# A four-layer hybrid decoder on 8 cores: output products of the recurrence issued right behind the state's product, and another order of the opening copies

### What is the reference?

```python
for layer in range(4):
    h = rmsnorm(x, norm_w[layer])
    x = x + (even_layer if layer % 2 == 0 else odd_layer)(h, ...)
y = rmsnorm(x, final_norm_w)

def even_layer(h, conv_hist, shift_prev, wkv_state, ...):
    proj = h @ w_in                       # 1024 -> 4224 columns
    # mixer A: short convolution with gates; mixer B: token shift, then
    # r, decay, k, v, kk, a for 8 heads of 64, then
    y, new_wkv = wkv7_scan(r, decay, k, v, kk, a, wkv_state)
    ...                                   # group norm, bonus, SiLU gate
    return concatenate([y_a, y_b]) @ w_out, ...

def wkv7_scan(r, decay, k, v, kk, a, S0):
    def step(S, inp):
        r_t, w_t, k_t, v_t, kk_t, a_t = inp
        sa = einsum('bhij,bhj->bhi', S, -kk_t)
        S = (S * w_t[:, :, None, :] + sa[..., None] * (kk_t * a_t)[:, :, None, :]
             + v_t[..., None] * k_t[:, :, None, :])
        return S, einsum('bhij,bhj->bhi', S, r_t)
    ...

def token_shift(q, prev, mu):             # prev: the state "sshift" of a sample
    prev_seq = concatenate([prev[:, None], q[:, :-1]], axis=1)
    return q + mu * (prev_seq - q), q[:, -1]
```

### Which lines change?

In a chunk whose output bank is already known to be free (every chunk but the first of a group of four, and the very first of the kernel's groups), the planner lays `cy` right behind `ch`, and the generator hands back control once, at the end of `ch`. Before, `cy` was laid when `vh` was over, just ahead of the next chunk's `cx`. The first chunk of the other groups keeps the order of before. In layer 0 the set-up of the even layer is laid once the first norm is planned, and the two copies of the samples' states are issued ahead of the second tile's input and no longer behind it.

```diff
 def gen_lora(P, L, items):
-    yield from until(P, lambda: L == 0 or P.past.get(("ends", L - 1), 0) == 5)
+    yield from until(P, lambda: P.did("hT", 0, 0) if L == 0 else P.past.get(("ends", L - 1), 0) == 5)
     P.step("even", L=L)
     P.past["even", L] = P.since
...
         yield P.step("vu", P.since, yheld=P.same.get("Y", []), **kw)
         P.same["Y"] = [("Yc", it["L"], it["pg"], it["tb"] * 8 + h * 4 + c)]
-        yield P.step("ch", P.since, **kw)
+        st = P.step("ch", P.since, **kw)
+        if c or not w["nth"]:
+            P.step("cy", P.since, **kw)
+            P.chaining = not lastc
+        yield st
         yield P.step("vh", P.since, **kw)
         if c == 0 and w["nth"]:
             yield from until(P, lambda: P.did("e0", w["nth"] - 1))
-        P.step("cy", P.since, **kw)
-        P.chaining = not lastc
-        yield P.called
+            P.step("cy", P.since, **kw)
+            P.chaining = not lastc
+            yield P.called
...
+    P.step("evenload", L=0)
     P.step("xload", L=-1, tb=1)
-    P.step("evenload", L=0)
```

### What did one profiled run look like?

The page is one execution under the profiler, slowest core; times in us unless marked ns, Lnnn a source line. Parts: engine busy times, 40 slices in busy tenths (PEclk is TensorE's granted clock), DMA queues, the critical chain, the costliest instruction groups (busy, mean ns, idle before and its releaser), DMA issues.

```text
span 2213.5 us, 63982 instructions; the slowest of 8 cores (2203.5 to 2213.5 us)
## 1 busy us (share of the span) xinstructions
PE 1870.0 (84%) x23334; PEld 1112.5 (50%) x23334; DVE 1360.4 (61%) x2669; ACT 1243.6 (56%) x2569; POOL 409.4 (18%) x514
## 2 busy tenths in 40 slices
PE   3788888878888797899989788878888889888998
PEld 1344556645545554444444455565545565444444
DVE  1576575556656645766665767745567674576666
ACT  3666676645576635562256666564567663556323
POOL 0023233223213200000002323213213230000000
PEclk8899999888999899999999999988899999999999
DMA  8120000110101246342261100021101123533306
GB/s 189 48 40 2 17 3 17 32 39 31 21 2 21 41 152 165 92 110 49 84 201 39 21 3 2 3 50 34 38 11 22 21 41 135 153 109 99 67 23 228
DMA packets 66740, 135.87 MB, mean 61 GB/s; under 512 B 9728, under 2 KB 21248, under 8 KB 62848
## 3 DMA queue, kind: packets, MB, share of 16 engines
q1 hardware_dynamic: 60384, 94.80, 13.0%
q0 software_dynamic: 6048, 36.98, 9.4%
HBM read 126.69 MB, written 42.04 MB: 76 GB/s over the span
## 4 chain that ended last, share of the span: by engine, by line
PE 57%; ACT 14%; DVE 13%; issue 12%; DMA 2%; POOL 1%; SPq 1%; DVEq 0%; ACTq 0%; POOLq 0%
PE p L1164 36%; ACT L1466 3%; DVE hT L1765 3%; ACT work L1492 2%; PE p L1186 2%; PE p L1423 2%; PE py L1186 2%; PE p L1258 2%; PE p L1395 2%; PE p L1269 1%; PE p L1277 1%; DMA work<-spT 1%; PE px L1312 1%; PE px L1303 1%; ACT work L1482 1%
## 5 line engine op out<-in xcount | busy, mean ns | idle before, releaser
L1164 PE MATMUL p<-hT,ws 128*128 128x512 bf16 (+2 forms) x4176 | 828.2, 354 | 71.4 <-DVE hT L1765 21.3
L1164 PEld LDWEIGHTS p<-hT,ws 128*128 128x128 bf16 x4176 | 380.8, 102 | 437.5 <-issue 146.1
L1466 ACT ACT_TABLE_LOAD x207 | 265.6, 1283 | 4.8 <-PEq L2292 1.1
L1503 ACT ACTIVATE work<-work 128x512 bf16<-128x512 f32 (+1 forms) x200 | 106.0, 559 | 125.8 <-DVE work L1774 38.2
L2170 POOL TENSOR_TENSOR Hp<-Hsum,eend 128x128 f32<-128x128 f32 x128 | 65.7, 513 | 546.0 <-DVE Hsum L1896 543.6
L1482 ACT ACTIVATE work<-p,prm 128x512 f32<-128x512 f32 (+1 forms) x130 | 81.6, 627 | 117.4 <-PE p L1164 101.9
L1164 PE MATMUL p<-yTa,ws 128*128 128x512 bf16 (+1 forms) x640 | 145.8, 351 | 0.0
L1164 PE MATMUL p<-yTb,ws 128*128 128x512 bf16 (+1 forms) x640 | 145.5, 350 | 0.0
L1774 DVE TENSOR_TENSOR work<-work,p 128x512 f32<-128x512 f32 (+1 forms) x160 | 94.4, 604 | 76.2 <-PE p L1164 66.6
L1186 PE MATMUL p<-cb 128*128 128x128 bf16 x1742 | 134.1, 240 | 2.4 <-DVE yTa L2076 1.2
L1896 DVE TENSOR_TENSOR Hsum<-Hp,px 128x128 f32<-128x128 f32 x128 | 36.5, 285 | 159.4 <-PE px L1313 147.0
(11 more groups left out here) (192 smaller groups left out, 3630.2 us busy)
## 6 DMA issues: line engine op xcount, KB each, us to landing
xd<-work SPq DMA_DIRECT2D x96, 256.0 KB, 2.5
work<-xd SPq DMA_DIRECT2D x96, 256.0 KB, 5.4
work<-xT SPq DMA_DIRECT2D x64, 256.0 KB, 7.4
ws<-w_even POOLq DMA_DIRECT2D x14, 1024.0 KB, 8.7
ws<-w_odd POOLq DMA_DIRECT2D x14, 1024.0 KB, 8.6
yT<-work SPq DMA_DIRECT2D x32, 256.0 KB, 2.1
ws<-w_even POOLq DMA_DIRECT2D x8, 768.0 KB, 7.3
Hs<-swkv SPq DMA_DIRECT2D x8, 512.0 KB, 3.7
```

What stands on the lines that cost most here:

```text
L1164: ins = mm(M.ps[ps[0]][:, cols], lhsT=M.WS[slot[0]][:, w0 + k * 128:w0 + (k + 1) * 128], rhs=src(k, sl), start=k == 0, stop=k == 7)
L1466: e.add_instruction(mybir.InstLoadActFuncSet(name=M.nc.get_next_instruction_name(), engine=mybir.EngineType.Activation, act_func_set_id=fu ...
L1503: A(out=M.b[k % 2][:, 0:n], in_=M.xb[tb % 2][:, k, 0:n], func=AF.Square).then_inc(*B.on("act_norm", ("sq",) + s["b"]))
```

### How fast was the old version?

| | |
|---|---|
| time, median of 3 runs | 2265.96 us (2213.31 to 2351.76) |
| profiled execution, its own time | 2214.58 us |
| its span on the slowest core | 2213.5 us (2203.5 on the fastest) |
| TensorE matmul busy | 1870.0 us, 84% |
| VectorE, ScalarE, GpSimd busy | 61%, 56%, 18% |
| chain of work that ended last | TensorE 57%, ScalarE 14%, VectorE 13%, issue 12%, DMA 2% |
| TensorE busy in 0 to 56 us | 22.75 us, DMA busy 0.82, 187 GB/s |
| TensorE busy in 56 to 200 us | 119.40 us of 144, DMA busy 0.14 |
| TensorE busy in 400 to 600 us | 168.57 us of 200 |

### What was predicted before the run?

TensorE was taken to bound the kernel where the recurrence runs, but not in the opening. The sum was 2213.3 - 8 (opening) - 2 (moved cy) = 2203 us; the prediction was 2204 us, range 2190 to 2258 us.

### Faster or slower?

The edit cost 1.8% of the run time.

The kernel after the change takes 1.0185 times the time of the kernel before, with a 95% interval of 1.0123 to 1.0248. The ratio leaves out executions in which the cores of one die ran at a lower clock; these stand in the medians over four runs of each, 2253.32 against 2240.65 us, which therefore show less of the loss. The runs that it takes lie between 2250.13 and 2264.76 us after the change and at 2213.31 and 2215.34 us before it. The profiled execution took 2255.31 us and its slowest core spans 2254.3.

What follows compares the result with a forecast made beforehand.

Steps and rivals of the forecast that it cites:

- Moving the output products right behind the state's product: In the chain, cy's 0.21 us leaves the way of the next cx; about 97 chunks bound it by 20 us, 2 counted.
- the opening: At layer 0's start, the normalised tile can start at about 21.5 us, 13 us earlier; 8 us counted at the end.
- Most chunks' wait for the state is filled by foreign work: In the chain, foreign work filling the wait for vh only comes behind cy instead of ahead, so cx starts no earlier.
- The strongest way to the other side: Planner's new order, shifted through four layers, puts long projections ahead of the chain; layers 0 and 2 end later, about 2235 us.

### Why was the prediction wrong?

The prediction was a gain, 2204 us against 2213.3, with a chance of 90% that the time stays within 2%; the kernel became slower by 1.85%, some 41 us. The main cause is that the change of the generator makes the planner lay a new order of everything else in layer 2, and this order packs worse: between its first and last chunk the layer takes 659.0 us in place of 618.9. With the matmuls of a chunk's output (`cy`) alone moved and everything else fixed, the kernel took 0.9979 of the time before and layer 2 615.5 us; with the new order kept and these matmuls alone moved back it took 1.0168 and layer 2 657.0 us.

- **Moving the output products right behind the state's product "changes no work", counted as 2 us of gain.** This is the step that failed, as it stood for the whole change of the chain. The diff moves more than these matmuls. It changes when a generator of a list scheduler takes its turn, and in layer 2 it gives 696 of 1,871 steps another predecessor. The whole kernel lost 41 us (1.85% of 2214) although the opening alone gains 5.3, so the chain's part is a loss of about 46 us where 2 us of gain were counted. For the moved matmuls alone the size was near, 4.7 us. The reason given for it, 0.21 us less ahead of the next chunk's first product where TensorE waits there for the state, isn't confirmed: that wait grew from 12.5 to 13.8 us, so the near size is in part luck.
- **Most chunks' wait for the state is filled by foreign work, so the next chunk's first product (`cx`) starts no earlier.** It held. With the output products moved alone, TensorE's projections and fillers stand between them and `cx`, and the wait of `cx` for the new state, 12.5 us before, did not shrink.
- **The opening: 13 us earlier at the first tile, 8 us at the end.** The mechanism held. The normalised tile started at 21.52 us where it had started at 34.83, and the first projection 13.3 us earlier, at 27.13 us. The kernel with the two changes of the opening alone kept 5.3 us of it at the end, so the term was a little too large. TensorE's next projections waited for weights, 5.04 us for the one at 47.26 us. In the kernel before, VectorE had stood still behind one wait although the norm's scale was ready at about 21 us; the Trainium skill (PSUM — Partial Sum Buffer, Engine vs sequencer instructions) says that the queues of ScalarE, VectorE and GpSimd are strict FIFO. By that rule a wait in front holds what is behind it, and the trace agrees: 14.91 us of idle time until the state landed at 33.75 us, and the norm starting 1.1 us after that.
- **The strongest way to the other side: a new order through all four layers, 2235 us.** It was the right mechanism. It was given about half of the loss that came and no place in the sum. It struck neither of the odd layers. In layer 0 it cost 8.1 us and in layer 2 40.1, with one rule for both.

How the worse order costs is read in layer 2 in two halves. TensorE is idle for 114.4 us in place of 92.2, and it is busy for 22 us more at a granted clock of 0.91 in place of 0.93. Its fillers are busy for 9.5 us more and its input projections, the same 1,136 matmuls, for 15.4. The number of fillers isn't the cause: the kernel with the change and with one number of the planner's table altered has 108 more of them in layer 2 than the kernel before and took 622.9 us there, and the slow one has 129 more. Nor is the clock the whole of it, as one core with a clock of 0.93 in layer 2 still took 650.8 us for the layer. The waits of TensorE inside layer 2 say that no single one took the idle time. Before:

```profile
PE px L1303 <- ACT X L1597: 11.8, 19, 1.8
PE px L1312 <- ACT U L1597: 7.8, 21, 1.4
...
PE px L1296 <- DVE Hb L1899: 3.2, 7, 0.9
...
PE p L1269 <- DVE work L1876: 2.5, 6, 0.6
```

and after:

```profile
PE px L1316 <- ACT U L1601: 11.6, 22, 1.6
PE px L1300 <- DVE Hb L1903: 10.5, 13, 1.7
PE p L1212 <- DVE work L1833: 8.9, 5, 3.1
PE p L1273 <- DVE work L1880: 7.6, 6, 3.9
PE px L1307 <- ACT X L1601: 6.3, 11, 1.5
```

Each row has the total in microseconds, the times and the longest. `X` and `U` are what ScalarE makes of the chain's first and second product, and `Hb` is the state. The waits of the chain for `X` shrank by 5.5 us; the one for the state grew by 7.3 and the one for `U` by 3.8. That of a matrix step for VectorE (line 1269 before, 1273 after) grew from 2.5 to 7.6, and one of a preparation step (line 1212) takes 8.9, where the whole kernel before had 2.3 for it. Which waits are left open changes with the order. Why the planner leaves just these open wasn't traced step by step.

The loss doesn't belong to the new rule under every order, as a pair of kernels with another number in the planner's table shows. With one modelled duration changed from 1.80 to 1.82 us the kernel without the change took 1.0068 and the kernel with it 0.9985 of the time before: the sign of the change's effect turned round, in layer 2 alone too (633.8 us without it, 622.9 with it). What stays open is why the chip lost 40 us in layer 2 where the planner's own model had 26.6 us, and by how much the new rule costs or gives on the average over many orders; two orders of each rule were measured, and they don't settle it.

### What carries over to other kernels?

Where a program lays out the order, a change to a rule is two changes, the instruction moved and everything that the scheduler then decides otherwise. Cost the second one first, by the scheduler's own modelled end (here 2359.8 against 2333.0 us, the right way and two thirds of the size) and by how many steps get another predecessor, and fix the order when the first one is to be measured. An order that has been kept because it was fast may be a fortunate one: all three new orders of layer 2 measured here were slower than the old one, by 4.0, 14.9 and 40.1 us, the first of which is hardly more than the scatter of some 3 us. So judge a rule over several tables of modelled times, and choose the table anew after the change.

### What did the runs show of the hardware?

The same projections took longer in the slower order. The 4,176 matmuls of the input projections took 354 ns each before and 358 after, 14.2 us more in all, for the same instructions on the same shapes; on the other cores with all their records it was 353 to 354 before and 355 to 358 after. The lines of the two pages:

```profile
L1164 PE MATMUL p<-hT,ws 128*128 128x512 bf16 (+2 forms) x4176 | 828.2, 354 | 71.4 <-DVE hT L1765 21.3
```

```profile
L1168 PE MATMUL p<-hT,ws 128*128 128x512 bf16 (+2 forms) x4176 | 842.4, 358 | 63.7 <-DVE hT L1769 24.0
```

It fell in layer 2, where they took 225.6 us in place of 210.2. The granted clock lies between two levels, 1.2 and 2.4 GHz; its mean over layer 2 was 0.93 of the higher with the old order and 0.91 with the new, and it was 0.89 between the two chunks that were 75.3 us apart where it had been 0.96. So this order was paid twice, in idle time and in slower work. It isn't so for each slower order: without the change and with the modelled 1.82 us, layer 2 took 14.9 us more than before, and the mean clock over it stayed at 0.93. The planner's model, which has one duration for each step, had 26.6 of the 40 us.
